# Cross attentions: queries, keys, values and softmax weights in high and low parts, three fp32r passes for each fp32 product

## What was changed

In both cross attentions queries, keys, values and transposed softmax weights each get a high part (a ScalarE copy to fp32r) and a low part (a VectorE subtraction), and the scores and the weighted values are computed in three fp32r passes. The parts of queries, keys and values are made slot by slot as the query slots finish; ScalarE, instead of TensorE, now waits for the keys and values, at the first query slot. The high part of the transposed weights is copied out of PSUM by ScalarE after the exponentials of the next head; VectorE's copy becomes a subtraction. The same functions serve both layers.

```diff
--- before.py
+++ after.py
@@ -100,7 +100,7 @@
 
     "first": ([("mem0", 8), ("w0", 3)], {"hi": None, "lo": None}),
 
-    "mix": ([("ssmt", 1), ("foxt", 1), ("xa0t", 1), ("nsat", 1), ("xa1t", 1)],
+    "mix": ([("ssmt", 1), ("foxt", 1), ("xa0x", 1), ("xa0t", 1), ("nsat", 1), ("xa1x", 1), ("xa1t", 1)],
             {"y": 1, "tr": 4, "hi": 8, "lo": 8}),
 }
 
@@ -111,7 +111,8 @@
         ("ffout", "hi"): 0, ("ffout", "lo"): 0, ("ffout", "sq"): 0, ("ffin", "sg"): 0,
         ("f2out1", "hi"): 0, ("f2out1", "lo"): 0,
         ("ln2", "acc"): 6, ("f1out0", "acc"): 7, ("f1out1", "mean"): 2, ("f1out1", "root"): 2,
-        ("nsw", "o"): 8, ("foxt", "y"): 2, ("xa0t", "y"): 0, ("nsat", "y"): 0, ("xa1t", "y"): 0}
+        ("nsw", "o"): 8, ("foxt", "y"): 2, ("xa0t", "y"): 0, ("nsat", "y"): 0, ("xa1t", "y"): 0,
+        ("xa0x", "y"): 0, ("xa1x", "y"): 0, ("xa0x", "tr"): 0, ("xa1x", "tr"): 0, ("xa0x", "lo"): 4, ("xa1x", "lo"): 4}
 SHARED = {}
 for _fam, (_steps, _kinds) in _FAMILIES.items():
     for _kind, _each in _kinds.items():
@@ -222,6 +223,8 @@
         hb = [place(f"hb{b}", [P, 2 * S], F32, 8 + 2 * b) for b in range(2)]
         Pr = [place(f"Pr{b}", [P, 2 * S], F32, 2 * b) for b in range(2)]
         PT = [place(f"PT{b}", [P, 4, P], F32, 4 + 2 * b) for b in range(2)]
+        PTl = [place(f"PTl{b}", [P, 4, P], F32R, 4 + 2 * b) for b in range(2)]
+        PTh = [place(f"PTh{b}", [P, 4, P], F32R, 8 + 2 * b) for b in range(2)]
         Ot = [place(f"Ot{b}", [P, 2, S], F32, 8 + 2 * b) for b in range(2)]
         AS = [place(f"AS{b}", [P, 4, P], F32, 2 * b) for b in range(2)]
         E = [place(f"E{b}", [P, 4, P], F32, 4 + 2 * b) for b in range(2)]
@@ -272,6 +275,9 @@
         bk_lo = [place(f"bk_lo{b}", [P, CMP_J, 60], F32R, 64 + 8 * b) for b in range(2)]
         Xk = place("Xk", [P, KC, S], F32, 40)
         Xv = place("Xv", [P, 2, D], F32, 8)
+        q_hi, q_lo = place("q_hi", [P, KC, S], F32R, 24), place("q_lo", [P, KC, S], F32R, 16)
+        Xk_hi, Xk_lo = place("Xk_hi", [P, KC, S], F32R, 48), place("Xk_lo", [P, KC, S], F32R, 40)
+        Xv_hi, Xv_lo = place("Xv_hi", [P, 2, D], F32R, 56), place("Xv_lo", [P, 2, D], F32R, 8)
         LC = place("LC", [P, 2, H * NCMP], F32, 52)
         HX = place("HX", [P, 2, HB], F32, 54)
         VB = place("VB", [P, 512], F32, 56)
@@ -652,7 +658,7 @@
                                                        src[:, t, ft * P:(ft + 1) * P], ident[:])
                     last.then_inc(q(name + ".tr"), 1)
 
-            def attention(name, heads, hd, keys, qk, pv, beside=None):
+            def attention(name, heads, hd, keys, qk, pv, beside=None, split=False):
 
 
                 per = S // hd
@@ -685,7 +691,11 @@
                             chunks = keys(t) // P
                             out = O[quarter % 2][:, t * S + within * hd:t * S + (within + 1) * hd]
                             for c in range(chunks):
-                                last = mm(out, PT[u % 2][:, at_[t] // P + c, :], pv(u, c), start=c == 0, stop=c == chunks - 1)
+                                part = at_[t] // P + c
+                                if split:
+                                    last = mm3(out, PTh[u % 2][:, part, :], PTl[u % 2][:, part, :], *pv(u, c), c == 0, c == chunks - 1)
+                                else:
+                                    last = mm(out, PT[u % 2][:, part, :], pv(u, c), start=c == 0, stop=c == chunks - 1)
                         last.then_inc(q(name + ".pv"), 1)
 
 
@@ -931,17 +941,21 @@
                            ready=before + ".lo" if slot == 0 else None, in_halves=(1, 4) if slot == 1 else None)
                     if slot == 0:
                         mean(before, L[0])
-                pe.wait_ge(*((s_back, 32) if l == 0 else (q("k1_back"), 32)))
 
                 def qk(h, t, out):
                     if t == 0:
                         taken(pe, j["q"] + h)
+                        pe.wait_ge(q(f"{name}x.lo"), nth(f"{name}x.lo", h + 1))
                     for c in range(2):
-                        last = mm(out, qT[:, 2 * h + c, t * P:(t + 1) * P], Xk[:, 2 * h + c, :],
-                                  start=c == 0, stop=c == 1)
+                        k, tk = 2 * h + c, slice(t * P, (t + 1) * P)
+                        last = mm3(out, q_hi[:, k, tk], q_lo[:, k, tk], Xk_hi[:, k, :], Xk_lo[:, k, :], c == 0, c == 1)
                     return last
 
-                attention(name, XH, 256, lambda t: S, qk, lambda h, c: Xv[:, c, h * 256:(h + 1) * 256])
+                def values(h, c):
+                    cols = slice(h * 256, (h + 1) * 256)
+                    return Xv_hi[:, c, cols], Xv_lo[:, c, cols]
+
+                attention(name, XH, 256, lambda t: S, qk, values, split=True)
                 transposes(name + "t", AO, lambda b: pe.wait_ge(q(name + ".o"), nth(name + ".o", b + 1)))
                 for slot in range(4):
                     gemm_a(st[f"xo{l}"], slot, j["o"] + slot, hid_hi, hid_lo,
@@ -1175,16 +1189,31 @@
                 result(st[name], slot)
                 act_(mem_out(name, slot), tiles2(G[j % 2]), ACT.Copy).then_inc(s_ev[j % 2], 1)
 
+            def cross_attention(name):
+                for u in range(XH + 1):
+                    if u < XH:
+                        exponents(name, XH, lambda t: S, 0, u)
+                    if u:
+                        done = u - 1
+                        act.wait_ge(q(name + ".tp"), nth(name + ".tp", done + 1))
+                        if done >= 2:
+                            act.wait_ge(q(name + ".pv"), nth(name + ".pv", done - 1))
+                        act_(PTh[done % 2][:], T[done % 2][:, :].rearrange("p (c n) -> p c n", c=4), ACT.Copy)\
+                            .then_inc(q(name + "x.hi"), 1)
+
             def attention(name, heads, keys, base, beside_=lambda u: None):
-                at_ = (0, keys(0))
                 for u in range(heads):
-                    for t in range(2):
-                        act.wait_ge(q(name + ".l"), nth(name + ".l", 2 * u + t + 1))
-                        col, both = base + t * heads + u, Pr[u % 2][:, at_[t]:at_[t] + keys(t)]
-                        act_(both, both, ACT.Exp, bias=nmax[:, col:col + 1], scale=-1.0,
-                             accum_out=ssum[:, col:col + 1]).then_inc(q(name + ".p"), 1)
+                    exponents(name, heads, keys, base, u)
                     beside_(u)
                 beside_(heads)
+
+            def exponents(name, heads, keys, base, u):
+                at_ = (0, keys(0))
+                for t in range(2):
+                    act.wait_ge(q(name + ".l"), nth(name + ".l", 2 * u + t + 1))
+                    col, both = base + t * heads + u, Pr[u % 2][:, at_[t]:at_[t] + keys(t)]
+                    act_(both, both, ACT.Exp, bias=nmax[:, col:col + 1], scale=-1.0,
+                         accum_out=ssum[:, col:col + 1]).then_inc(q(name + ".p"), 1)
 
             def hi_and_squares(name, ft, gain, squares=True):
 
@@ -1477,7 +1506,14 @@
                     splits_to(st[f"xq{l}"].n0 + slot + AHEAD)
                     if slot == 0:
                         root(before, L[0][:, 0:S], eps2)
-                attention(name, XH, lambda t: S, 0)
+                        act.wait_ge(*((s_back, 32) if l == 0 else (q("k1_back"), 32)))
+                        act.wait_ge(q("k1_out"), 32)
+                    two, cols = slice(2 * slot, 2 * slot + 2), slice(slot * 256, (slot + 1) * 256)
+                    act_(Xk_hi[:, two, :], Xk[:, two, :], ACT.Copy)
+                    act_(Xv_hi[:, :, cols], Xv[:, :, cols], ACT.Copy)
+                    taken(act, st[f"xq{l}"].j0 + slot)
+                    act_(q_hi[:, two, :], qT[:, two, :], ACT.Copy).then_inc(q(name + "x.hi"), 1)
+                cross_attention(name)
                 features_hi(name + "t", 0)
                 residual(f"xo{l}", st[f"xo{l}"], lambda ft: ("ffn2", 8 * l + ft), 2, 1)
 
@@ -1727,7 +1763,7 @@
             def factors_of(quarter, per):
                 return rs[:, quarter % 2, 0:2 * per].rearrange("p (t h) -> p t h", t=2)
 
-            def attention(name, heads, hd, keys, masks, base, take, beside_=lambda step: None, factors=None):
+            def attention(name, heads, hd, keys, masks, base, take, beside_=lambda step: None, factors=None, split_=False):
 
                 per = S // hd
                 at_ = (0, keys(0))
@@ -1747,8 +1783,13 @@
                         dve.wait_ge(q(name + ".tp"), nth(name + ".tp", u + 1))
                         if u >= 2:
                             dve.wait_ge(q(name + ".pv"), nth(name + ".pv", u - 1))
-                        v.tensor_copy(PT[u % 2][:, 0:chunks, :], T[u % 2][:, 0:chunks * P].rearrange("p (c n) -> p c n", c=chunks))\
-                            .then_inc(q(name + ".pt"), 1)
+                        weights = T[u % 2][:, 0:chunks * P].rearrange("p (c n) -> p c n", c=chunks)
+                        if split_:
```

(23 more changed lines are left out.)

## The program it belongs to

```python
XATTN_HEADS = 4
XATTN_HEAD_DIM = D_MODEL // XATTN_HEADS      # 1024 // 4

def memory_cross_attention(h, mem_n, w_q, w_kv, w_o):
    B, S, D = h.shape
    N = mem_n.shape[1]
    Hx, dh = XATTN_HEADS, XATTN_HEAD_DIM
    q = (h @ w_q).astype(F32).reshape(B, S, Hx, dh) * dh ** -0.5
    k, v = jnp.split((mem_n @ w_kv).astype(F32), 2, axis=-1)
    k = k.reshape(B, N, Hx, dh)
    v = v.reshape(B, N, Hx, dh)
    p = jax.nn.softmax(jnp.einsum('bqhd,bkhd->bhqk', q, k), axis=-1)
    o = jnp.einsum('bhqk,bkhd->bqhd', p, v).reshape(B, S, D)
    return o.astype(h.dtype) @ w_o

def second_block(...):
    for i in range(DEPTH_2):
        ...
        x = x + memory_cross_attention(rms_norm_2(x, xattn_norm[i]), rms_norm_2(mem, mem_norm[i]),
                                       xattn_w_q[i], xattn_w_kv[i], xattn_w_o[i])
        x = x + 0.5 * swiglu_ffn(rms_norm_2(x, ffn2_norm[i]), ffn2_w_in[i], ffn2_w_out[i])
    return rms_norm_2(x, final_norm)
```

## The kernel as it stood

| | |
|---|---|
| profiled execution, its own time | 1563.05 us |
| its span | 1560.9 us |
| mean granted TensorE clock | 0.994 of full speed |
| busy: TensorE, VectorE, ScalarE | 98%, 68%, 54% of the span |
| chain that ended last: TensorE, VectorE, DMA, ScalarE | 83%, 9%, 4%, 3% |
| ScalarE, high part of a weight slot (L1112) | 258 times, 1767 ns mean; 1.9 us near the cross attentions |
| VectorE, low part of a weight slot (L1674) | 253 times, 2121 ns mean |
| ScalarE, copy of 128x256 from SBUF (L1192) | 56 times, 506 ns mean |

### Its profile

One profiled execution on the slowest core, in us unless ns is written; L12 is line 12 of the kernel. 1 busy time (PEld: TensorE's weight loads), 2 busy tenths in 40 slices (PEclk: granted clock), 3 DMA queues, 4 the chain that ended last, 5 costly groups with the idle time before them and its releaser, 6 DMA issues.

```text
span 1560.9 us, 31485 instructions
## 1 busy us (share of the span) xinstructions
PE 1530.4 (98%) x13032; PEld 1509.9 (97%) x13032; DVE 1066.1 (68%) x1518; ACT 838.3 (54%) x1227; POOL 172.4 (11%) x224
## 2 busy tenths in 40 slices
PE   6999999999999999999999999999999999999998
PEld 6899999999999999999999999999999999999997
DVE  6897878986556666575666556665667776576653
ACT  6575656755546444463544444444566665454443
POOL 2013200410113400010100000000100121000000
PEclk9999999999999999999999999999998999999999
DMA  9762973465554554562555565545654124355553
GB/s 376 263 224 91 366 300 136 140 250 193 198 199 147 199 197 158 197 224 104 188 192 196 166 223 191 188 164 187 230 194 165 53 81 167 107 189 192 187 173 119
DMA packets 45122, 293.12 MB, mean 188 GB/s; under 512 B 5200, under 2 KB 6496, under 8 KB 15712
## 3 DMA queue, kind: packets, MB, share of 16 engines
q1 hardware_dynamic: 41184, 265.49, 47.7%
q0 software_dynamic: 3840, 26.23, 4.2%
HBM read 288.02 MB, written 3.67 MB: 187 GB/s over the span
## 4 chain that ended last, share of the span: by engine, by line
PE 83%; DVE 9%; DMA 4%; ACT 3%; issue 1%; POOL 0%; SPq 0%; DVEq 0%; POOLq 0%; ACTq 0%
PE G L464 24%; PE G L465 24%; PE G L466 24%; DVE w_lo L1674 3%; PE O L688 3%; DMA mod_w<-w_ada 2%; PE T L676 1%; DMA mod_x<-w_ada 1%; PE L L940 1%; ACT w_hi L1112 1%; DMA raw<-w_xk 1%; DVE XB L1948 1%; PE L L824 1%; DVE mod_x L1641 1%; PE L L1072 1%
## 5 line engine op out<-in xcount | busy, mean ns | idle before, releaser
L1674 DVE TENSOR_TENSOR w_lo<-raw,w_hi 128x2048 fp32r<-128x2048 f32 (+1 forms) x253 | 536.1, 2121 | 211.8 <-ACT w_hi L1112 211.2
L464 PE MATMUL G<-x_hi,w_hi 128*128 128x256 f32 (+1 forms) x2153 | 601.0, 279 | 3.0 <-DVE w_lo L1674 1.9
L465 PE MATMUL G<-x_lo,w_hi 128*128 128x256 f32 (+1 forms) x2153 | 597.4, 277 | 0.0
L466 PE MATMUL G<-x_hi,w_lo 128*128 128x256 f32 (+1 forms) x2153 | 597.2, 277 | 0.0
L1112 ACT ACTIVATE w_hi<-raw 128x2048 fp32r<-128x2048 f32 (+1 forms) x258 | 455.3, 1767 | 131.3 <-DMA raw<-w_ffout 35.5
L464 PEld LDWEIGHTS G<-x_hi,w_hi 128*128 128x128 f32 (+1 forms) x2153 | 405.7, 188 | 7.3 <-DVE w_lo L1674 3.0
L466 PEld LDWEIGHTS G<-x_hi,w_lo 128*128 128x128 f32 (+1 forms) x2153 | 405.7, 188 | 0.1
L465 PEld LDWEIGHTS G<-x_lo,w_hi 128*128 128x128 f32 (+1 forms) x2153 | 405.6, 188 | 0.1
L464 PE MATMUL G<-hid_hi,w_hi 128*128 128x256 f32 x1271 | 355.7, 280 | 1.2 <-DVE hid_lo L1817 0.6
L466 PE MATMUL G<-hid_hi,w_lo 128*128 128x256 f32 x1271 | 351.3, 276 | 0.0
L465 PE MATMUL G<-hid_lo,w_hi 128*128 128x256 f32 x1271 | 351.3, 276 | 0.0
(11 more groups left out here) (451 smaller groups left out, 1937.8 us busy)
## 6 DMA issues: line engine op xcount, KB each, us to landing
raw<-w_f1in SPq DMA_DIRECT2D x44, 1024.0 KB, 4.8
raw<-w_f2in SPq DMA_DIRECT2D x44, 1024.0 KB, 4.7
raw<-w_f1out SPq DMA_DIRECT2D x32, 704.0 KB, 4.0
raw<-w_f2out SPq DMA_DIRECT2D x32, 704.0 KB, 4.0
raw<-w_ffin SPq DMA_DIRECT2D x16, 1024.0 KB, 4.9
raw<-w_ffout SPq DMA_DIRECT2D x16, 1024.0 KB, 4.8
mod_x<-w_ada POOLq DMA_DIRECT2D x12, 1024.0 KB, 7.7
mod_w<-w_ada POOLq DMA_DIRECT2D x8, 1024.0 KB, 13.2
```

The lines of the kernel that those rows point to most:

```text
L464: mm(out, l_hi, r_hi, start=start, stop=False)
L465: mm(out, l_hi, r_lo, start=False, stop=False)
L466: return mm(out, l_lo, r_hi, start=False, stop=stop)
L1674: v.tensor_tensor(w_lo[b][:, 0:s.size], raw[b][:, 0:s.size], w_hi[b][:, 0:s.size].bitcast(F32), ALU.subtract).then_inc(s_lo, 1)
```

## On the chip

Change in run time: +0.85%.

The kernel with the change took 1577.12 us (median of 6 runs, 1573.22 to 1579.37) against 1563.41 us (6 runs, 1561.67 to 1566.05): a ratio of 1.0085, 95% interval 1.0072 to 1.0098. It is slower by 13.7 us, about twice the 6.4 us that were forecast. The profiled execution took 1577.8 us with a span of 1575.6 us.

The account below looks back on a forecast made before the run. The prediction took TensorE as the bound around the change (busy 98% of the span, 83% of the chain of waits). Losses of 3.4 us in the second attention and about 3.0 in the first gave 1564.6 + 6.4 = 1571 us, range 1565 to 1576.

Parts of the forecast that it names:

- the 6.4 us that were forecast: Both cross attentions: output transposes start 3.4 us later in the second, the first loses about 3.0.
- one chain of 5.5 us over both engines: Query slot: ScalarE split 1.9, VectorE low weights 2.25, queries 0.6, ScalarE copy 0.65, with handovers 5.5 us.
- a lag of five us: Query slots, second cross attention: first queries written at 1318.0, five us behind TensorE, no longer made up.
- the first maximum would come 4.8 us later: VectorE, second cross attention: first maximum, at 1332.06 before, stands behind the queries' low parts, 4.8 us later.
- TensorE would idle 5.4 us before the first transposes: Second cross attention: TensorE has two heads of scores by 1332.9 and idles until 1338.3.
- the longer hand-over of split weights: Second cross attention after 1338.3: four heads including it need about 10.8 us, output transposes start near 1349.1.
- The prediction's gain of 5.9 us from cheaper products: Both attentions, 32 products each: 0.43 us fp32 against 0.34 for three passes, 64 x 0.09 = 5.9 us less.
- The way named for the other side: Query slots: short handovers let VectorE catch up before the last slot, 5.9 us stay, ends at 1558.7; faster 0.09.

## Afterwards

### Why the prediction was right in direction and wrong in size

**The main cause.** The change makes ScalarE and VectorE answer each other in every query slot, puts three subtractions of 128x512 into each slot, and so delays the first row maximum; TensorE, whose products became cheaper, then idles 4.2 and 4.6 us in the two attentions. With the query copies moved one slot later, and nothing else changed, VectorE wrote the last queries as early as before the change, the idle time was 2.5 us and the kernel took 1571.2 us. With the two subtractions for keys and values left out as well, the idle time was 0.5 us and the kernel took 1564.6 us against 1563.9 for the kernel before (ratio 0.9998, interval 0.9988 to 1.0009); with all in place it took 1577.1. Of the first maximum's delay of 4.2 and 4.6 us the later copies alone took off 1.7 and 2.1, and the subtractions left out behind them 2.2 more: the engines' waiting for each other and the volume of VectorE's new work both count. The kernel with both edits lacks the low parts of keys and values; it shows the cause and is no substitute for the change.

**What held.** The prediction said that a query slot would become one chain of 5.5 us over both engines, that a lag of five us would not be made up, and that the first maximum would come 4.8 us later. Measured: a round of 5.4 us, a lag of 4.9 us at the first queries and still 4.0 at the last (second attention), and a maximum that is later by 4.2 us in the first attention and by 4.6 in the second. It said that TensorE would idle 5.4 us before the first transposes; it idled 4.2 and 4.6, and this error hid a part of the miss below. That the chain and not the volume sets the round was shown by leaving out two of the three subtractions of each slot alone: the round stayed at 5.41 us.

**The step that failed.** Of the time from the first transposes to the output transposes the prediction said: "From there the four heads, with the longer hand-over of split weights, need about 10.8 us." They took 13.8 and 14.2 us, where the kernel before needs 12.15. Two things were missing.

- The handover was sized too small by about 1.85 us an attention (12.65 less 10.8). With the clock kept up, by filling the idle time with unused products, the four heads took 12.70 and 12.63 us: no faster than before, although TensorE has less to do. The high part of a head's weights stands on ScalarE behind the exponentials of the next head, and the low part on VectorE behind that. Behind the third head's low part VectorE takes the first head's result out of PSUM, and TensorE, which needs those accumulators for the third head, waits 1.5 us. In the kernel with the later query copies and without the two subtractions the four heads took 12.63 us; with the weighted values there put back to single fp32 products, and the scores still split, the wait was gone and they took 11.90. Those 11.90 less what cheaper values would save (16 x 0.07) give 10.8 (an estimate): the forecast had left next to nothing for the handover. How much of the 1.85 us an earlier place for the first head's result would give back was not tested.
- The granted clock was not thought of at all. Around TensorE's idle time it fell from 1.00 to 0.50, 2.4 to 1.2 GHz, and the first 3.5 and 4.2 us after the wait ran at about half rate, score passes 0.21 us apart instead of 0.12. Filling the idle time kept it at 1.00 and took 1.1 and 1.6 us off the two attentions. The Trainium skill, "TensorE: Matmul & The Clock Gate", section "HAM oscillation — how this bites in real kernels", describes such a course: a wait leaves TensorE idle, its clock is throttled, and the work behind the wait starts cold. The trace agrees: 0.50 granted after the wait, and passes 0.21 us apart.

**The gain.** The prediction's gain of 5.9 us from cheaper products was sized from the weight products, where a set of three passes takes 0.34 us. Between the heads the passes are 0.12 us apart, 0.36 for three, against 0.43 for an fp32 product: 64 x 0.07 = 4.6 us (an estimate from the traces). None of it reached the end, since TensorE waits longer than that.

**The sum.** In the profiled executions the two attentions, from first score to output transposes, went from 15.6 to 21.0 and from 15.6 to 21.9 us: 11.7 us, where 6.4 were forecast. The span grew by 14.7. The other 3.0 us lie where the change does nothing: about 1.3 before the first attention and 1.8 between the two. Before the first attention the granted clock (in a window's row the third number from the end) fell in this execution where it did not in the kernel before. One window after the change shows it,

```profile
300.00:305.00 5.00, 5.00 (x34) 5.00 (x33) 4.39 (x13) 4.02 (x6) 0.00 (x0) 0.71 0.00 0
```

and the same window of the kernel before:

```profile
300.00:305.00 5.00, 5.00 (x45) 5.00 (x45) 5.00 (x15) 4.72 (x8) 0.00 (x0) 1.00 0.00 0
```

Between the attentions it fell in both executions, for longer after the change: its mean from 1165 to 1220 us is 0.88, against 0.91 before. Such falls vary from run to run: the changed kernel's six runs go from 1573.2 us at a mean clock of 0.993 to 1579.4 at 0.987. Whether the change makes those outside the attentions more frequent stays open; no experiment was made on it. In the kernel with the query copies one slot later the mean over that last stretch is 0.94, more than in the kernel before.

The way named for the other side, in which the handovers are short and 5.9 us remain, did not come about: even with the front freed of its delay the time was that of the kernel before.

### What to carry to other kernels

Before making an engine's work cheaper, count what the new operands cost on the engines that feed it, and in what order: if two engines each wait for the other's answer once per step, the step is their sum, and taking work off one of them may shorten nothing (two subtractions less left the round at 5.4 us). Put the new work one step later, behind what the next step needs, and take off enough of it to catch up: here only both together gave the loss back, and at the price of the low parts of keys and values. And price an idle time of TensorE at its length plus what the clock costs behind it, here 1.1 to 1.6 us after 4.2 to 4.6 us of idling. Look, too, at what stands behind the new work in an engine's order: a result that was ready early can be taken out late, and the next user waits for it.

### What the runs showed of the hardware that was not expected

- The granted clock's fall is not settled by the length of the idle time alone. In the kernel with the query copies moved later, TensorE idled 2.50 us before the first transposes in both attentions of one execution; in the first the clock fell (0.60 over the next 3.6 us), in the second it stayed at 1.00. In the changed kernel it fell 2.2 us after TensorE began to idle in the second attention; in the first it stood at 1.00 through the 4.2 us of idling and fell as the work resumed. In the four attentions in which TensorE idled 0.49 us (the kernels with both edits) it stayed at 1.00.
- A set of three fp32r passes on 128x256 took 0.34 us in the weight products and 0.36 in the attention, at a granted clock of 1.00 in both. The reason was not looked for.
